# Four reorderings in the front of a hybrid encoder layer with a mixture of experts

## The diff under test

Three of the four pieces move work of the front on PE and its readers, and the fourth reorders DVE. (a) ACT copies the two turned tiles of the first Hyena group to SBUF ahead of the first tap of the third Hyena job. (b) The four turns of q and k stand ahead of gate job 8 on PE; ACT reads gate 8 after the Conformer sigmoids and the exponential of lambda. (c) In the attention loop DVE combines the weights of heads 1 to 3 ahead of the adaLN sum that they stood behind. (d) The two turns of the attention output stand between the merges of branches 1 and 2, and no longer behind branch 2. No computation is added or removed.

```diff
--- before.py
+++ after.py
@@ -102,8 +102,8 @@
     jobs += [("hyT20", "act"), ("hyT21", "act"), ("q0", "dve"), ("q1", "dve"), ("inv10", "dve"), ("inv11", "dve")]
     jobs += [("k0", "dve"), ("zT0", "act"), ("zT1", "act"), ("k1", "dve"), ("v0", "dve"), ("v1", "dve")]
     jobs += [("gate4", "act"), ("mean", "dve"), ("gate5", "act"), ("var", "dve")]
-    jobs += [("gate6", "act"), ("gate7", "act"), ("gate8", "act")]
-    jobs += [(f"qkT{j}{t}", "act") for j in range(2) for t in range(TT)]
+    jobs += [("gate6", "act"), ("gate7", "act")]
+    jobs += [(f"qkT{j}{t}", "act") for j in range(2) for t in range(TT)] + [("gate8", "act")]
     for h in range(HEADS + 2):
         if h < HEADS:
             jobs += [(f"score{h}{c}", "act") for c in range(2)]
@@ -114,9 +114,9 @@
         if 0 < h <= HEADS:
             jobs += [(f"aT{h - 1}", "act")]
     jobs += [(f"gate{i}", "act") for i in LAST_GATES]
-    jobs += [(f"merge{n}{m}", "dve") for n in (1, 2) for m in range(4)]
+    jobs += [(f"merge1{m}", "dve") for m in range(4)]
     jobs += [("oT0", "act"), ("oT1", "act")]
-    jobs += [(f"merge0{m}", "dve") for m in range(4)]
+    jobs += [(f"merge{n}{m}", "dve") for n in (2, 0) for m in range(4)]
     jobs += [(f"adab{i}", "act") for i in range(2)] + [(f"mod2T{i}", "dve") for i in range(4)]
     jobs += [("out00", "dve"), ("const", "dve"), ("out01", "dve"), ("out10", "dve"), ("h2T00", "act"), ("h2T01", "act")]
     jobs += [("out11a", "dve"), ("logits0", "dve"), ("h2T10", "act"), ("out11b", "dve"), ("rank0", "dve")]
@@ -972,7 +972,7 @@
             for m in range(WT):
                 ins = pe.matmul(b[:, 0:SEQ], ones[:, :], cf_sq[:, m, :], start=m == 0, stop=m == WT - 1)
             end(ins)
-            for i in (6, 7, 8):
+            for i in (6, 7):
                 gate(i)
 
             for j in range(2):
@@ -982,6 +982,7 @@
                     for h in range(HEADS):
                         ins = pe.transpose(b[:, h * P:(h + 1) * P], qkv[:, j, t, h * P:(h + 1) * P], ident[:, :])
                     end(ins)
+            gate(8)
             wait_emptied(pe, "qkT11")
 
             def scores(h):
@@ -1044,8 +1045,6 @@
 
             wait_emptied(pe, "zT1")
             merge(1, br_hy)
-            pe.wait_ge(br_cf_ready, 1)
-            merge(2, br_cf)
             pe.wait_ge(o_ready, 1)
             for i in range(2):
                 b = job(f"oT{i}")
@@ -1055,6 +1054,8 @@
                         ins = pe.transpose(b[:, (m * TT + t) * P:(m * TT + t + 1) * P],
                                            att[:, t, c:c + P], ident[:, :])
                 end(ins)
+            pe.wait_ge(br_cf_ready, 1)
+            merge(2, br_cf)
             wait_emptied(pe, "oT1")
             merge(0, br_at)
             for i in range(2):
@@ -1396,13 +1397,15 @@
                     ins = act.activation(cf_cv[:, c, :], b[:, m * SEQ:(m + 1) * SEQ], ACT.Sigmoid,
                                          bias=vec[:, 0, bias:bias + 1])
                 out_of("", ins)
-            def hyena_out(i):
+            def hyena_in_out(i):
                 b = product(act, f"hy{i}")
                 for m in range(2):
                     c = 2 * i + m
                     ins = act.activation(hy_in[:, c, 1:SEQ + 1], b[:, m * SEQ:(m + 1) * SEQ], ACT.Identity,
                                          bias=vec[:, 0, V_BIN + c:V_BIN + c + 1])
                 out_of("", ins)
+
+            def first_tap(i):
                 wait_emptied(act, f"hy{i}")
                 for m in range(2):
                     c = 2 * i + m
@@ -1418,9 +1421,15 @@
                 for n in range(2):
                     copy_out(f"u{o}{2 * n}", u_even[n])
 
-            for i in range(3):
-                hyena_out(i)
+            def hyena_out(i):
+                hyena_in_out(i)
+                first_tap(i)
+
+            hyena_out(0)
+            hyena_out(1)
+            hyena_in_out(2)
             hyena_turned(0)
+            first_tap(2)
             even_part(0)
             hyena_out(3)
             hyena_out(4)
@@ -1449,7 +1458,6 @@
             gate_out(6)
             root(4, ln_rt, ln_ms)
             gate_out(7)
-            gate_out(8)
             for j in range(2):
                 for t in range(TT):
                     b = product(act, f"qkT{j}{t}")
@@ -1462,6 +1470,7 @@
 
             act.wait_ge(lam_ready, 2)
             act.activation(lam_s[:, 2:4], lam_s[:, 0:2], ACT.Exp).then_inc(lam_exp, 1)
+            gate_out(8)
             for h in range(HEADS + 2):
                 if h < HEADS:
                     for c in range(2):
@@ -1914,13 +1923,19 @@
                 emptied_here(dve.tensor_copy(att[:, :, h * P:(h + 1) * P],
                                              b[:, 0:2 * P].rearrange("p (t e) -> p t e", t=TT)))
 
-            for h in range(HEADS):
-                combine(h)
-                if h + 2 < HEADS:
-                    score_max(h + 2)
-                ada_sum(h)
-                if h:
-                    o_out(h - 1)
+            combine(0)
+            combine(1)
+            score_max(2)
+            ada_sum(0)
+            combine(2)
+            o_out(0)
+            score_max(3)
+            ada_sum(1)
+            combine(3)
+            o_out(1)
+            ada_sum(2)
+            ada_sum(3)
+            o_out(2)
             o_out(HEADS - 1)
             emptied_here.wait()
```

## What the kernel has to compute

```
mod = silu(c) @ w_ada + b_ada;  sh1, sc1, g1, sh2, sc2, g2 = split(mod, 6)
h = rmsnorm(x, norm1_g) * (1 + sc1) + sh1
q, k, v, hy_in, cf_in, gates = split(h @ w_in + b_in)      # 512 each, hy 1536, cf 1024, gates 3072
q, k = rope(rmsnorm(q)), rope(rmsnorm(k))                   # 4 heads x 2 halves of 64
lam = exp(sum(lam_q1 * lam_k1)) - exp(sum(lam_q2 * lam_k2)) + lam_init
p = softmax(q k' / 8);  a = p[:, 0] - lam * p[:, 1];  o_att = rmsnorm(a @ v) * (1 - lam_init)
u = dwconv3(hy_in);  v, x1, x2 = split(u);  z = v
for n, xg in enumerate((x1, x2)):
    z = xg * (long_conv(z, filters[n]) + d_bias[n] * z)     # by Fourier transforms; o_hy = z
u = cf_in[a] * sigmoid(cf_in[g]);  o_cf = silu(layernorm(dwconv31(u)))
merged = sum over the branches n of (branch_n @ w_branch[n]) * sigmoid(gates_n)
x = x + g1 * (merged @ w_out)
h = rmsnorm(x, norm2_g) * (1 + sc2) + sh2
x = x + g2 * moe(h, top 4 of 32 experts)                    # gate-up 1024 x 2048, down 1024 x 1024 each
```

## Where the time went without the edit

| | us |
|---|---|
| median of 3 runs | 1287.55 (1287.28 to 1287.77) |
| span of the profiled execution | 1285.7 |
| PE busy | 1213.0 (94%) |
| DVE busy | 407.6 (32%) |
| ACT busy | 200.3 (16%) |
| PE busy, 211 to 224 us | 11.22 of 13 |
| PE busy, 301 to 318 us | 16.08 of 17 |
| PE busy, 318 to 354 us, DMA share there | 35.97 of 36, 0.61 |

### Its profile

One profiled execution on the slowest core, in us unless ns is written; L12 is line 12 of the kernel. 1 busy time (PEld: TensorE's weight loads), 2 busy tenths in 40 slices (PEclk: granted clock), 3 DMA queues, 4 the chain that ended last, 5 costly groups with the idle time before them and its releaser, 6 DMA issues.

```text
span 1285.7 us, 14060 instructions
## 1 busy us (share of the span) xinstructions
PE 1213.0 (94%) x5542; PEld 580.8 (45%) x5542; DVE 407.6 (32%) x781; ACT 200.3 (16%) x402; POOL 33.1 (3%) x50
## 2 busy tenths in 40 slices
PE   6999999999999999999999998989999999989897
PEld 1777478888554343334333333433333333333332
DVE  5178895885312211121121112121311211121213
ACT  3222004230131010011101001100111010011100
POOL 3300100001000000000000000000000000000000
PEclk9999999999999999999999999999999999999999
DMA  9953442879599999999999999999999999999995
GB/s 372 378 183 121 142 162 97 312 286 385 239 371 401 428 426 426 427 429 427 429 428 429 428 429 427 427 430 426 430 427 429 427 428 427 430 427 427 427 426 216
DMA packets 52643, 475.22 MB, mean 370 GB/s; under 512 B 3985, under 2 KB 4145, under 8 KB 23938
## 3 DMA queue, kind: packets, MB, share of 16 engines
q1 hardware_dynamic: 51474, 471.26, 88.2%
q0 software_dynamic: 1136, 3.51, 0.8%
HBM read 473.70 MB, written 1.05 MB: 369 GB/s over the span
## 4 chain that ended last, share of the span: by engine, by line
PE 64%; DMA 31%; DVE 2%; ACT 1%; issue 1%; SPq 1%; DVEq 0%
PE bank L1183 17%; DMA ring_sb<-w_down 15%; DMA area_3h_sb<-w_down 15%; PE bank L1282 12%; PE bank L887 10%; PE bank L1138 5%; PE bank L1298 3%; PE bank L1041 3%; PE bank L896 3%; PE bank L1082 2%; PE bank L1152 1%; DMA ring_sb<-w_ada 1%; DVE area_sb L1909 1%; PE bank L1238 1%; PE bank L812 1%
## 5 line engine op out<-in xcount | busy, mean ns | idle before, releaser
L1183 PE MATMUL bank<-ring_sb,area_sb 128*64 128x512 f32 x1280 | 343.5, 597 | 5.1 <-DMA ring_sb<-w_gu 4.9
L1282 PE MATMUL bank<-ring_sb,area_sb 128*64 128x512 f32 x752 | 225.6, 604 | 23.6 <-DMA ring_sb<-w_down 9.6
L1183 PEld LDWEIGHTS bank<-ring_sb,area_sb 128*64 128x64 f32 x1280 | 107.2, 137 | 179.3 <-issue 177.5
L1183 PE MATMUL bank<-area_sb 128*64 128x512 f32 x640 | 172.6, 597 | 9.4 <-DMA ring_sb<-w_gu 9.4
L887 PE MATMUL bank<-area_3h_sb,ring_sb 128*128 128x256 f32 x704 | 154.2, 379 | 0.0
L887 PEld LDWEIGHTS bank<-area_3h_sb,ring_sb 128*128 128x128 f32 x704 | 133.2, 190 | 20.1 <-issue 1.8
L1282 PEld LDWEIGHTS bank<-ring_sb,area_sb 128*64 128x64 f32 x752 | 67.8, 138 | 125.3 <-issue 117.1
L2168 DVE TENSOR_SCALAR area_sb<-bank 128x512 f32<-128x512 f32 x32 | 22.1, 691 | 274.0 <-PE bank L1183 274.0
L1183 PEld LDWEIGHTS bank<-area_sb 128*64 128x64 f32 x640 | 53.8, 137 | 116.3 <-issue 116.3
L2192 DVE TENSOR_TENSOR area_sb<-area_sb,bank 128x512 f32<-128x512 f32 x64 | 44.1, 688 | 172.6 <-PE bank L1298 172.6
L2199 DVE TENSOR_TENSOR area_sb<-bank,area_sb 128x512 f32<-128x512 f32 x32 | 22.1, 692 | 237.8 <-PE bank L1282 222.3
(11 more groups left out here) (283 smaller groups left out, 858.5 us busy)
## 6 DMA issues: line engine op xcount, KB each, us to landing
ring_sb<-w_gu SPq DMA_DIRECT2D x80, 2048.0 KB, 26.9
ring_sb<-w_down SPq DMA_DIRECT2D x47, 2048.0 KB, 24.6
area_sb<-w_gu SPq DMA_DIRECT2D x40, 2048.0 KB, 35.8
ring_sb<-w_in SPq DMA_DIRECT2D x14, 2048.0 KB, 10.3
ring_sb<-w_ada SPq DMA_DIRECT2D x12, 2048.0 KB, 10.3
area_3h_sb<-w_gu SPq DMA_DIRECT2D x8, 2048.0 KB, 36.3
area_sb<-w_down SPq DMA_DIRECT2D x8, 2048.0 KB, 35.6
area_3h_sb<-w_down SPq DMA_DIRECT2D x7, 2048.0 KB, 37.5
```

Of the source, the lines that this page charges most:

```text
L1183: ins = pe.matmul(bank[n][r, :], xT[:, k, r], w[e][:, n * 512:(n + 1) * 512], start=False, stop=k == KT - 1, skip_group_check=True)
L1282: ins = pe.matmul(bank[4 + n][r, :], hidT[:, k, e * SLOTS:(e + 1) * SLOTS], w[e][:, kk // 2, kk % 2, n * 512:(n + 1) * 512], start=False, ...
```

## Expected

The prediction took PE to set the pace in the front and transfers to feed the expert stage. Waits of 1.1 + 1.1 + 1.4 + 0.9 = 4.5 us removed gave 1283.2 us, range 1281.8 to 1285.4.

## On the chip

The edit saved 0.57% of the run time.

| | before | after |
|---|---|---|
| launch, median us | 1287.41 (4 runs, 1286.67 to 1287.77) | 1280.13 (4 runs, 1278.98 to 1281.32) |
| ratio of the times | | 0.9943 (95% interval 0.9931 to 0.9954) |
| span of the profiled execution, us | 1285.7 | 1279.3 |
| idle of PE from 211 to 244 us | 1.78 + 0.19 + 0.51 | 0 |

The kernel became 7.3 us faster, more than forecast and outside the range. By the interval the gain lies between 5.9 and 8.9 us. The order of the instructions is the only thing changed, and the profiled executions differ by 6.4 us. The question is where more than the forecast 4.5 us came from. In what follows a turn is a transpose done by PE, and "to the experts" means up to the first expert matmul, at 363.54 us before, behind the routing work that follows the output projection.

A forecast was written before the change was run, and what follows sets the result against it.

The forecast's parts named there:

- the six waits: PE's front: the frequency transform's wait shrinks about 1.1 us; waits at scores (1.1), three weight turns (1.4), last merge (0.9) go.
- The sum: PE's idle time removed in the front: 1.1 + 1.1 + 1.4 + 0.9 = 4.5 us.
- the lambda wait: Attention loop: ACT reaches lambda's exponential some 6 us earlier, so the softmax of head 0 no longer starts late.
- the gain would reach the end nearly one for one: Expert stage: its transfer stream starts when PE releases slots, so the front's 4.5 us should reach the end nearly whole.
- The strongest case for slower: Merges: branch 2's third job waits for a bank; if DVE's sums end some 10 us later, 1291 us; slower, chance 0.02.
- The range: Whole launch: 1281.8 to 1285.4 us around a point of 1283.2 us.

## Afterwards

### Why the kernel got faster by more than the prediction said

**The main cause.** PE stood still at six places in the front for copies of ACT and combinations of DVE. The reordering put independent work of PE there, or let ACT or DVE do the awaited work earlier. PE's time from the first Hyena turn to the first expert matmul fell from 273.25 to 267.85 us in the profiled executions, and to 267.83 us in a second trace of the changed kernel: 5.4 us. The pieces add up to it. With ACT's copies of the turned tiles moved alone this stretch was 1.10 us shorter, with the turns of q and k moved alone 2.04, with DVE's combinations moved alone 1.06. With the output turns moved alone the stretch of the merges was 1.18 us shorter. The sum is 5.38 us. The launches gained 7.3 us in the first measurement and 5.2 us in the second; what lies beyond 5.4 us is taken up below under the range.

**What bounds the front, and the six waits: right.** The prediction took PE as the pace-maker of the front and named five waits that would go and one that would shrink. The five went, and the wait ahead of the first frequency transform kept 0.96 of its 2.07 us, which matches the 1.09 us tap that was moved from ahead of it. No new wait on PE took their place.

**The sum: mis-sized by 0.9 us.** This is the step that failed. The prediction took the idle time in a wait's row for what its removal gives, 1.1 + 1.1 + 1.4 + 0.9 = 4.5 us, and PE won 5.4. The end of a matmul in the trace lies about 0.17 us behind the point at which the next could have started: where work follows without a wait, the next row begins before the listed end of the last (a merge group listed as 283.76 + 27.79 = 311.55 us is followed at 311.39 us). A wait's row counts idle from that end. So a stall that goes altogether gives its idle plus this overlap: 1.09 us for a row of 0.92 at the merge, 0.82 for 0.65 at the first weight turn, 1.06 for 0.69 over the two later turns. Small differences in the work around a stall come on top. The merge behind the wait ran some 0.1 us longer than one without a wait, which makes 1.18 us for that stall. The gate job now between the key turns and the scores takes 0.09 us more from start to start than elsewhere, which leaves 1.20 us for a row of 1.13. A stall that only shrinks gives just the difference, as at the frequency transform (1.10 us). The Trainium skill, TensorE: Matmul & The Clock Gate, under "Step-by-step: what each phase is for", says that a matmul's drain overlaps the next one's fill, and under "Single matmul latency" it gives about 166 ns as the constant part of one bf16 matmul in the warm state. The rows overlap by 0.16 to 0.17 us here, in float32, which agrees in size. The Trainium skill, Perfetto Trace Analysis, under "Tensor Engine Instruction (MATMUL, LD_WEIGHTS)", adds that the end shown is estimated from the instruction's size; rows that overlap fit that.

**That the lambda wait would clear the first weight turn: right.** With the turns of q and k moved alone, DVE began the score maxima at 213.55 us right behind the scores and the 0.65 us wait was gone, while the waits of 0.19 and 0.51 us at the second and third weight turns stayed. With DVE's order changed alone it was the other way round. In the full change DVE starts the maxima at 211.98 us, and it was 218.28 us before.

**That the gain would reach the end nearly one for one: right as far as the runs can tell.** From the first expert matmul to DVE's last addition the kernel took 916.9 us before and 917.2 us after. With 12 matmuls added ahead of the merges of the changed kernel the experts started 5.21 us later and the launch was 5.0 us longer; it took 1286.83 us, a ratio of 0.9996 (0.9988 to 1.0005) to the kernel before. The expert stage is held by transfers, with a DMA share of 1.01 at 428 GB/s from 600 to 800 us, so it has no slack in which lost time could be made up. Its stream starts with slots that PE frees: SP stood 30.5 us for a slot that the output projection held, in the traces before and after alike. The Trainium skill, DMA: Bandwidth & Descriptors, under "Bandwidth", measures 425 GB/s for 16 MB and puts the ceiling of the ports at 435; the 428 GB/s of this trace lie between the two.

**The strongest case for slower: did not come.** It was that the output turns take two banks earlier and the third job of the next branch waits for a bank that DVE empties only after four sums of 18.05 us. DVE's sums ended at 285.0 us, some 5 us before that job (at about 290.7 us, an estimate from the merge's rows), and PE ran the 128 matmuls of the last two branches without a wait.

**The range: too narrow, on a point set too high.** A front shorter by 5.4 us alone gives 1287.4 - 5.4 = 1282.0 us, just inside the range of 1281.8 to 1285.4. The first measurement gave 1280.13, 1.9 us below that. Single launches of one kernel scatter more than the three times of before (1287.28 to 1287.77) suggested: the kernel before took 1285.65 to 1290.37 us in 31 launches, the changed one 1278.98 to 1283.02 in ten. The changed kernel's repeat gave 1281.80 us and a gain of 5.2 us by medians, or a ratio of 0.9953 (0.9938 to 0.9967), which holds 5.4 us; the first ratio, from four launches, puts the gain at 5.9 to 8.9 us. Most of the 1.9 us is likely scatter: in the two traces of the changed kernel the expert stage is no shorter than before (917.2 and 917.8 against 916.9 us), from 200 to 800 us behind the first expert matmul the transfers ran at 428 GB/s in all eight traces, and the kernel with the 12 added matmuls leaves no room for 2 us that hang on the new order alone. But over all launches the changed kernel averages 1280.9 us (ten) and the kernel before 1287.3 us (52), 6.4 us with a 95% interval of some 1.2 us either way, and each piece alone also gained more by its median (1.8, 2.4, 1.4 and 2.1 us) than PE did in its trace. Whether up to 1 or 2 us beyond the 5.4 belong to the change, say by the earlier start of the experts, stays open.

### What to carry to other kernels

When waits of TensorE are to be removed, measure from start to start across the gap, not by the idle time: a stall that goes altogether gave 0.07 to 0.26 us more than its row here, and five such stalls made up the 0.9 us that the sum lacked. Small gains in a stage ahead of a transfer-bound one counted in full here, as far as the scatter lets one see, since the engine that gained is the one that frees the transfers' slots; a known piece of extra work put at the same place tests that cheaply. Where a forecast speaks of a few microseconds in a thousand, its range has to hold the scatter of single launches, which three times before do not show.

### What the runs showed that I had not expected

**PE's granted clock can fall behind a short wait.** In the execution with only the output turns moved, PE waited 2.07 us for the turned tiles, and the eight matmuls after it took 5.40 us where they take 3.70 us elsewhere. The windows of that kernel around the place:

```profile
88.00:93.00 5.00, 2.93 (x18) 2.53 (x17) 4.99 (x13) 2.89 (x6) 0.00 (x0) 1.00 0.39 147
93.00:98.00 5.00, 5.00 (x9) 1.98 (x9) 0.42 (x1) 1.19 (x2) 0.00 (x0) 0.66 0.00 0
98.00:104.00 6.00, 6.00 (x29) 5.30 (x28) 5.83 (x10) 0.00 (x0) 0.00 (x0) 1.00 0.00 0
```

The granted clock is 0.66 as the mean of five microseconds, part of them at the lower level of 1.2 GHz and part at 2.4 GHz, and 1.00 on both sides. The traces before and after the change show 1.00 over the same work. The dip cost 1.7 us in one execution, as much as a piece of the change brings; what sets it off in one execution and not in another the runs do not tell.

Such dips also go with the length of the expert stage. Over the 30 us up to DVE's last addition, where the transfers run out and PE's work ends the kernel, the mean granted clock was 1.00 in the shortest stage (915.3 us, ACT's copies moved alone). It was 0.94 in the five stages of 916.4 to 917.3 us, and 0.89 in the two longest (917.8 us in the changed kernel's second trace, 919.5 us with the 12 matmuls added). That the dips are the cause is argued from this order, not tested.

**The same instructions ahead of the change did not take the same time.** PE reached the first Hyena turn, which no kernel's edit precedes, at 90.29 us before, 90.38, 90.04, 89.24 and 89.57 us with the four single pieces, 89.58 and 89.73 us in the two traces of the changed kernel, and 89.75 us with the added matmuls. With the 915.3 to 919.5 us of the expert stage this is of the size of the scatter between launches.
